# One more expert matrix loaded ahead, a halved last output product, a first gather in quarters, another choice of the top two experts, and a gate load moved behind the inversion

**Trace summary.** One profiled execution on the slowest core, in us unless ns is written; L12 is line 12 of the kernel. 1 busy time (PEld: TensorE's weight loads), 2 busy tenths in 40 slices (PEclk: granted clock), 3 DMA queues, 4 the chain that ended last, 5 costly groups with the idle time before them and its releaser, 6 DMA issues.

```text
span 823.3 us, 10554 instructions
## 1 busy us (share of the span) xinstructions
PE 633.9 (77%) x4582; PEld 393.3 (48%) x4582; DVE 175.6 (21%) x350; ACT 112.9 (14%) x244; POOL 32.5 (4%) x87
## 2 busy tenths in 40 slices
PE   5999999899999999999746646656657647656655
PEld 4888865888888888554313113213213113112111
DVE  1246566560010225244201001001001001000002
ACT  2234041142100120132000000000000000000002
POOL 5800000010000000000000000000000000000000
PEclk9999999999999999999977878868868878978878
DMA  8932520300432359755999999999999999999993
GB/s 264 378 120 104 204 103 10 147 3 26 166 118 103 110 197 390 324 191 232 429 431 425 428 430 426 427 431 427 428 431 426 429 430 426 430 428 427 431 415 149
DMA packets 36544, 244.79 MB, mean 297 GB/s; under 512 B 2542, under 2 KB 3644, under 8 KB 24732
## 3 DMA queue, kind: packets, MB, share of 16 engines
q1 hardware_dynamic: 36044, 243.31, 72.5%
q0 software_dynamic: 464, 0.94, 0.5%
HBM read 243.20 MB, written 1.05 MB: 297 GB/s over the span
## 4 chain that ended last, share of the span: by engine, by line
PE 56%; DMA 36%; SPq 3%; issue 2%; DVE 2%; ACT 1%; ACTq 0%; POOL 0%; DVEq 0%; POOLq 0%
DMA ring<-in_exp_w_dram 36%; PE ps L506 26%; PE ps L924 9%; PE ps L948 3%; PE ps L839 3%; PE ps L634 2%; SPq L316 2%; SPq L321 1%; PE ps L648 1%; PE ps L659 1%; PE ps L661 1%; PE ps L608 1%; PE ps L936 1%; PE ps L905 0%; PE ps L856 0%
## 5 line engine op out<-in xcount | busy, mean ns | idle before, releaser
L924 PE MATMUL ps<-ring,xg 128*32 128x512 f32 x384 | 134.3, 719 | 57.6 <-DMA late_scan<-in_exp_w_dram 57.6
L506 PE MATMUL ps<-hT,ring 128*128 128x256 f32 x800 | 175.0, 380 | 0.1
L924 PE MATMUL ps<-arena,xg 128*32 128x512 f32 x336 | 127.3, 728 | 57.7 <-DMA ring<-in_exp_w_dram 57.7
L506 PEld LDWEIGHTS ps<-hT,ring 128*128 128x128 f32 x800 | 151.8, 190 | 22.2 <-issue 1.3
L924 PEld LDWEIGHTS ps<-ring,xg 128*32 128x32 f32 x384 | 31.2, 130 | 107.2 <-issue 107.2
L924 PEld LDWEIGHTS ps<-arena,xg 128*32 128x32 f32 x336 | 28.6, 131 | 104.7 <-issue 104.7
L948 PE MATMUL ps<-ring,hidT 128*32 128x512 f32 x160 | 62.8, 735 | 18.6 <-DMA late_scan<-in_exp_w_dram 17.7
L948 PE MATMUL ps<-arena,hidT 128*32 128x512 f32 x176 | 62.8, 716 | 18.4 <-DMA ring<-in_exp_w_dram 18.4
L924 PE MATMUL ps<-late_mixer,xg 128*32 128x512 f32 x128 | 72.1, 728 | 0.0
L924 PE MATMUL ps<-late_scan,xg 128*32 128x512 f32 x112 | 62.1, 719 | 0.0
L1648 DVE TENSOR_TENSOR arena<-arena,ps 128x512 f32<-128x512 f32 x8 | 5.5, 687 | 263.4 <-PE ps L924 263.4
(11 more groups left out here) (335 smaller groups left out, 756.8 us busy)
## 6 DMA issues: line engine op xcount, KB each, us to landing
ring<-in_exp_w_dram SPq DMA_DIRECT2D x34, 2048.0 KB, 18.9
arena<-in_exp_w_dram SPq DMA_DIRECT2D x32, 2048.0 KB, 19.4
ring<-in_w_in_dram SPq DMA_DIRECT2D x13, 2048.0 KB, 8.5
late_mixer<-in_exp_w_dram SPq DMA_DIRECT2D x11, 2048.0 KB, 23.5
late_scan<-in_exp_w_dram SPq DMA_DIRECT2D x11, 2048.0 KB, 28.3
ring<-in_w_branch_dram SPq DMA_DIRECT2D x3, 2048.0 KB, 7.8
arena<-in_exp_w_dram SPq DMA_DIRECT2D x12, 512.0 KB, 11.4
ring<-in_w_out_dram SPq DMA_DIRECT2D x2, 2048.0 KB, 7.5
```

Of the source, the lines that this page charges most:

```text
L506: mm = pe.matmul(b[:, i * T:(i + 1) * T], w[:, k, (c0 + i) * P:(c0 + i + 1) * P], rhs[:, k, :], start=(k == 0), stop=(k == nk - 1))
L924: mm = pe.matmul(ps[strip(e), 4 + g, :], xg[b][:, k, strip(e)], w[:, k, :], start=(k == 0), stop=(k == KD - 1))
```

**Old kernel.**

- median of 3 runs: 824.51 us (824.13 to 826.43)
- profiled execution, its own time: 825.08 us
- span of the profile: 823.3 us
- PE busy: 633.9 us (77%), 4582 instructions
- DVE busy: 175.6 us (21%), 350 instructions
- ACT busy: 112.9 us (14%), 244 instructions
- POOL busy: 32.5 us (4%), 87 instructions
- read from memory: 243.20 MB, 297 GB/s over the span
- chain that ended last: PE 56%, DMA 36%, all else under 4% each

**Task.**

```python
h = rmsnorm(x, norm1_g); z = h @ w_in                     # q k v, gates, pooling, RWKV columns
y_attn, y_rwkv, y_pool = moba_attention(...), rwkv7_time_mix(...), multiscale_pool(...)
merged = sum_b sigmoid(gate_b) * (y_b @ w_branch[b])
x = x + merged @ w_out
h2 = rmsnorm(x, norm2_g)
glog = h2 @ rg_w + rg_b;  grp = argmax(glog)              # top 1 of 4 groups
elog = (h2 @ re_w + re_b) of that group                   # 8 experts
top_v, top_i = top_k(elog, 2)
wts = softmax(top_v) * softmax(glog)[grp]
x = x + sum over the two experts of wts * ((silu(h2 @ w1[e]) * (h2 @ w3[e])) @ w2[e])
out = rmsnorm(x, final_norm_g)
```

**Modification.**

- A tenth expert matrix (the second w2 of the first quad) is loaded ahead, in two halves of 1 MB: one in `blk(12, 2)`, issued behind the first quarters, and one in the place of `merged`, issued after the last output product. The chunks behind it move one place on in the ring, and SyncE's loop begins with the seventh chunk of a quad.
- `silu`, `hid`, `pos` and `wts` move out of `blk(12)` and `blk(13)`.
- The last output product (512 columns) becomes two of 256, with transposes, copies and router parts to match.
- The first gather is done in four quarters, interleaved with the quarters of the first expert product; VectorE and ScalarE copy two quarters each.
- The top two experts are found with `max` (the eight largest) and `match_replace`, in place of two rounds of maximum, first position and mask. The order of the operations behind it changes a little, and the split into first and second expert is made later.
- The load of the gate piece `gA0`, and what SyncE issues after it, waits for the fill `U_3`.
- Two copies of the inverse's diagonal blocks move from ScalarE to GpSimd.

```diff
-    plan += [("wo0", 0), ("wo1", 0), ("wo2", 0), ("x2T0", 1), ("x2T1", 1), ("rt0", 1), ("x2T2", 1), ("wo3", 0)]
-    plan += [("x2T3", 1), ("rt1", 1), ("cs", 1)]
+    plan += [("wo0", 0), ("wo1", 0), ("wo2", 0), ("x2T0", 1), ("x2T1", 1), ("wo3", 0), ("rt0", 1), ("x2T2", 1), ("x2T3", 1), ("wo4", 0)]
+    plan += [("x2T4", 1), ("rt1", 1), ("cs", 1)]
...
+        FIRST_BANKS = (6, 5, 7, 6)
+        early_half = [blk(12, 2), gm[:, 1].rearrange("p k t -> p (k t)")]
+        EARLY = 2
...
-            r = c if d == 0 and c < RING else CHUNKS * d + c - 1
+            r = c if d == 0 and c < RING else CHUNKS * d + c - EARLY
...
+                if name == "gA0":
+                    sp.wait_ge(full, FULL["U_3"])
                 sp.dma_start(piece(name), piece_src[name].rearrange("(k p) c -> p k c", p=P)).then_inc(
...
             first_quarter(2)
             first_quarter(3)
+            part_dma(sp, early_half[0], half_in[0], 2, 1, 0, 2, 0)
...
-            sp.wait_ge(full, FULL["wo3"])
+            sp.wait_ge(full, FULL["wo4"])
             matrix(0, 0, 8, 0)
-            for e in range(1, QUAD):
-                sp.wait_ge(s["first_done"], e)
+            part_dma(sp, early_half[1], half_in[1], 2, 1, 2, 4, 0)
+            for e in (2, 3):
+                sp.wait_ge(s["first_done"], e - 1)
                 matrix(0, 0, 8 + e, e)
...
+            HEAD = 6
+            sp.wait_ge(s["first_done"], 3)
+            matrix(0, 1, 0, QUAD)
+            sp.wait_ge(s["group_done"], 1)
+            matrix(0, 1, 1, QUAD + 1)
+            sp.wait_ge(s["group_done"], 2)
+            for c in range(2, HEAD):
+                matrix(0, 1, c, QUAD + c % QUAD)
...
             wait_drained(g, "T32_0", "T32_1", "T32_2", "T32_3", "at4", "at5")
+            for half in range(2):
+                rows = slice(64 * half, 64 * half + 64)
+                nc.gpsimd.tensor_copy(invT[rows, :, rows], triT[rows, :, :]).then_inc(s["diag_ok"], 1)
+            g.wait_ge(s["diag_ok"], 2)
...
-            for half in range(2):
-                wait_drained(a, "T32_0", "T32_1", "T32_2", "T32_3")
-                rows = slice(64 * half, 64 * half + 64)
-                a.activation(invT[rows, :, rows], triT[rows, :, :], ACT.Copy).then_inc(s["diag_ok"], 1)
...
-            output(1, 1, 0, 4)
+            output(3, 1, 512, 256)
             need("rwg_ok", 1)
-            router(0, 0)
-            router(0, 1)
-            x2_transposes(1, 0)
-            output(1, 1, 4, 6)
-            router(1, 0)
-            output(1, 1, 6, KD)
-            x2_transposes(1, 1)
-            router(1, 1)
+            router(0, 0, 0, 4)
+            router(1, 0, 4, 8)
+            x2_transposes(2, 1, 0, 4)
+            output(4, 1, 768, 256, 0, 4)
+            x2_transposes(3, 1, 4, 6)
+            router(2, 1, 0, 4)
+            output(4, 1, 768, 256, 4, KD)
+            router(3, 1, 4, 6)
+            x2_transposes(4, 1, 6, 8)
+            router(4, 1, 6, 8)
...
+            def first_gather(q):
+                if q == 2:
+                    wait_drained(pe, "cs")
+                if q == 3:
+                    pe.wait_ge(s["first_x0"], 1)
+                for kk in range(2):
+                    for t in range(TT):
+                        mm = pe.matmul(ps[:, FIRST_BANKS[q], kk * P:(kk + 1) * P], xhat[:, t, 2 * q + kk, :],
+                                       selp[:, t, :, :].rearrange("p e c -> p (e c)"), start=(t == 0), stop=(t == TT - 1))
+                mm.then_inc(s["first_gathered"], 1)
...
             def first_up_group():
+                first_gather(0)
                 for q in range(4):
+                    if q < 3:
+                        first_gather(q + 1)
                     pe.wait_ge(chunk_in[q], 64)
-                    if q == 2:
-                        pe.wait_ge(s["xgb_ok"], 1)
+                    pe.wait_ge(s[f"first_x{q}"], 1)
...
-                first_max(t, el2[:, t, :], NE, top1[:, t:t + 1], cand[:, t, :])
-                link(v.tensor_scalar(one1[:, t, :], cand[:, t, :], key[:, t:t + 1], None, ALU.is_equal))
-                link(v.scalar_tensor_tensor(out=el2[:, t, :], in0=one1[:, t, :], scalar=-2 * FAR, in1=el2[:, t, :],
-                                            op0=ALU.mult, op1=ALU.add))
-                first_max(t, el2[:, t, :], NE, top2[:, t:t + 1], cand[:, t, :])
-                v.scalar_tensor_tensor(out=assigned[:, t, :], in0=cand[:, t, :], scalar=key[:, t:t + 1],
-                                       in1=one1[:, t, :], op0=ALU.is_equal, op1=ALU.add).then_inc(s["cs_in"], 1)
+                link(v.max(best8[:, t, :], el2[:, t, :]))
+                link(v.tensor_copy(pair8[:, t, 0:2], best8[:, t, 0:2]))
+                link(v.match_replace(cand[:, t, :], pair8[:, t, :], el2[:, t, :], NEVER))
+                v.tensor_scalar(assigned[:, t, :], cand[:, t, :], NEVER, None, ALU.is_equal).then_inc(s["cs_in"], 1)
...
-            free(v.tensor_reduce(small[:, 54:55], bank("cs")[:, 64:96], AX.X, ALU.max), "cs")
             choose(cand, slice(0, QUAD))
+            free(v.tensor_reduce(small[:, 54:55], bank("cs")[:, 64:96], AX.X, ALU.max), "cs")
```

More of the change, by code:

```diff
@@ L33 @@
 FAR = 1e30
+NEVER = 3e38
 PIECE = 4096
@@ L166, in trunk_and_experts @@
         final_rstd = sb("final_rstd", [P, TT])
+        best8 = sb("best8", [P, TT, 8])
+        pair8 = sb("pair8", [P, TT, 8])
+        lead8 = sb("lead8", [P, TT, 8])
         ps = ctx.enter_context(nc.psum_tensor("ps", [P, 8, 512], F32))
@@ L221, in trunk_and_experts @@
         scratch = sb("scratch", [P, 512], over="hT")
-        silu, hid = blk(13)[:, 0:512], blk(13)[:, 512:1024]
-        pos = blk(12)[:, 0:TT * NPOS].rearrange("p (t n) -> p t n", t=TT)
-        wts = blk(12)[:, 512:512 + TT * NPOS].rearrange("p (t n) -> p t n", t=TT)
+        silu = sb("silu", [P, HID], over="lora_up")
+        hid = sb("hid", [P, HID], over="gate_up")
+        pos = sb("pos", [P, TT, NPOS], over="poolw")
+        wts = sb("wts", [P, TT, NPOS], over="causal")
         lg = gate_up[:, 0:TT * 36].rearrange("p (t n) -> p t n", t=TT)
@@ L241, in trunk_and_experts @@
         early_in = ctx.enter_context(nc.semaphore("early_in"))
+        half_in = [ctx.enter_context(nc.semaphore(f"half_in{n}")) for n in range(2)]
         SEMS = ("tri_ones_ok wts_ok x_in0 x_in1 par_in x_again quads_ok "
@@ L246, in trunk_and_experts @@
                 "v_ok bonin_ok ar_ok prob_ok pool_ok ysq_ok sigg_ok merged_ok xhat_ok rstd2_ok rwg_ok g2_in cs_in "
-                "scattered xga_ok xgb_ok "
+                "scattered xga_ok xgb_ok first_gathered first_x0 first_x1 first_x2 first_x3 "
                 "group_done selT_ok hid_ok hid_full hidT_ok y_ok const_ok ssq k_ok norm_ok "
@@ L290, in trunk_and_experts @@
                      "pool": "pool1", "gC0": "gC0b", "gC1": "gC1b", "pC": "pC3", "gA0": "gA0b", "gA1": "gA1b",
[L291 removed]
+                     "pA": "pA3", "gB0": "gB0b", "gB1": "gB1b", "pB": "pB3", "wo0": "wo2", "wo1": "wo4"}
         def piece(name):
@@ L364, in _, with load @@
             matrix(0, 0, 7, 3)
-            sp.wait_ge(full, FULL["wo3"])
+            sp.wait_ge(full, FULL["wo4"])
             matrix(0, 0, 8, 0)
-            for e in range(1, QUAD):
-                sp.wait_ge(s["first_done"], e)
+            part_dma(sp, early_half[1], half_in[1], 2, 1, 2, 4, 0)
+            for e in (2, 3):
+                sp.wait_ge(s["first_done"], e - 1)
                 matrix(0, 0, 8 + e, e)
-            def quad_loads(j, d, first, last=False):
+            def load(j, d, c, first):
                 i = j * 2 + d
[L373 to L384, removed]
+                sp.wait_ge(s["group_done"], i * 3 + ((c + 4) // QUAD - 2 if c < RING else 1))
+                matrix(j, d, c, sp.snap(first + c % QUAD, min_val=0, max_val=NE - 1))
+            HEAD = 6
[6 more added lines that the diff above has]
+                matrix(0, 1, c, QUAD + c % QUAD)
             sp.wait_ge(s["quads_ok"], 1)
@@ L388, in _ @@
             with sp.Fori(0, pairs) as j:
-                for d in (1, 2):
-                    quad_loads(j, d, ((j * 2 + d) % QUADS) * QUAD)
-            quad_loads(pairs, 1, NE - QUAD, last=True)
+                for d, low, high in ((1, HEAD, CHUNKS), (2, 0, CHUNKS), (3, 0, HEAD)):
+                    for c in range(low, high):
+                        load(j, d, c, ((j * 2 + d) % QUADS) * QUAD)
+            last = NE - QUAD
+            for c in range(HEAD, RING):
+                load(pairs, 1, c, last)
+            sp.wait_ge(s["group_done"], (pairs * 2 + 1) * 3 + 1)
+            for e in range(QUAD):
+                place, arrived, _ = chunk_at(pairs, 1, 8 + e // 2)
+                part_dma(sp, place, arrived, 2, last + e, 0, 2, e % 2)
+            for k in (2, 3):
+                place, arrived, _ = chunk_at(pairs, 1, 8 + k)
+                for e in range(QUAD):
+                    part_dma(sp, place, arrived, 2, last + e, k, k + 1, e)
             sp.wait_ge(s["outd_ok"], 1)
```

(149 more changed lines are left out.)

1 line of the change is left out of this document (removed).

**Forecast.** The prediction took the kernel as bound by expert weights, its end set by the stream's restart and bytes left; 4.9 + 1.9 + 1.1 + 0.2 + 1.2 + 1.4 = 10.7 us gave 813.8, put at 814.2 us, range 811.5 to 818.0.

**After the run.** Change in run time: -1.7%.

| | before | after |
|---|---|---|
| median | 824.32 us (4 runs) | 811.25 us (809.91 to 811.85, 4 runs) |
| ratio | | 0.983, 95% interval 0.9812 to 0.9848 |
| profiled execution | 825.08 us, span 823.3 us | 811.85 us, span 810.1 us |
| PE, DVE, ACT, POOL busy | 633.9, 175.6, 112.9, 32.5 us | 631.7, 175.2, 111.2, 35.2 us |
| read from memory | 243.20 MB at 297 GB/s | 243.20 MB at 301 GB/s |

A forecast was written before the change was run, and what follows sets the result against it.

The forecast's parts named there:

- the term for the trunk: Upstream of the experts: two copies handed to GpSimd remove most of TensorE's 1.6 us wait for ScalarE's attention copies, 1.4 us.
- One more matrix ahead: Expert weight stream: 2.10 MB more fetched in idle transfer time, 4.9 us less behind the restart at 428 GB/s.
- strongest case against itself: New choice operations, and TensorE stalls from GpSimd copies or later gate load, cost 5 us each: near 826 us; slower 0.02.
- The quartered gather: Before the first expert product: it begins after 16 gather matmuls, not 32, saving 1.9 us.
- The halved last product: Behind the last output product: shorter addition, transposes, copy and router steps, about 1.2 us, ScalarE's row scale becoming the later input.
- The choice of experts and slots: Behind the group mask: four operations for nine save 1.1 us; choosing slots before the reduction gives 0.2.

**Why the prediction was wrong in size.**

The prediction said 814.2 us, at most 818.0 and at least 811.5; the kernel took 811.25, and the gain was 13.1 us where 10.7 had been summed. The direction and the place (the restart of the weight stream) held. The step that failed is the term for the trunk, the part ahead of the experts. The 811.25 lies just below the range because two other misses, on the choice of experts and on the output product, hid about 1 us of that one.

**The main cause of the outcome.** The end is the time at which the expert weights' stream restarts plus the bytes left behind it. The restart came 8.38 us earlier (its load issued at 370.46 instead of 378.84 us), and the stream behind it was 4.8 us shorter (439.6 instead of 444.5 us to the end of the span). Of the 8.38, 5.1 came from the trunk, 1.8 from the quartered gather, 1.2 from the halved last product's tail and 0.55 from the choice of experts and slots, less 0.26 that the output product took more. Of the trunk's 5.1, most is the third gate's load moved out of the inversion: with that load and the 1 MB of x behind it put back alone, the kernel took 813.76 us, 2.5 more.

**One more matrix ahead: 4.9 us said, 4.8 measured.** The 2.10 MB went into transfer time that had been idle, and the stream from restart to end was shorter by their time at 428 GB/s, more closely than the profiles repeat (437.9 to 439.7 us in five of them). With only nine matrices ahead, and the waits of SyncE's loop as before, the kernel took 817.72 us, 6.5 more. The rest above 4.9 is partly a gap: with the faster start, three loads issued from 369.31 us had to last until the next at 384.00, and the transfer share fell to 0.90. The changed kernel issues a fourth at 378.06 and has no such gap. The prediction didn't see that the earlier restart needs the earlier fourth load.

**The trunk: 1.4 us said, 5.1 measured. This is the step that failed.** The prediction read the one named wait (1.6 us, for ScalarE's attention copies) and said of the third gate's load only that it had time enough behind the inversion. It asked what the later load could harm and not what the early one did harm. In the kernel before, the load of 2 MB and the 1 MB of x behind it ran at 402 GB/s during the inversion, and TensorE stood still for 2.84 us in that time, with nothing named as its releaser; then its granted clock was 0.57, and one step took 3.49 us instead of 2.03. The inversion, from the last 16 matmuls of its first stage to the first product behind the attention, took 45.21 us and now takes 39.55. With both loads put back early it took 43.11 us, and the kernel 813.76; with the gate's 2 MB alone put back, 43.75 us, and the kernel 813.95; with both loads moved in the kernel before and nothing else, 40.44 us, and the kernel 821.92, 2.9 us faster than before. With the two copies alone put back on ScalarE the inversion took 40.69 us: they are worth 1.1. So the loads are 3.6 to 4.8 us of the inversion by three profiles and 2.5 to 2.9 us by the medians. The inversion gained 5.66 us in all, and 0.55 was given back, since it began that much later in this profile.

The two measures need not agree, since a profile is one execution. The one with both loads early was the slowest of its four runs (815.41 us, median 813.76); in it the idle time was split (1.57 and 1.00 us) and the clock stayed at 1.00. In that of the kernel before with the loads moved, the inversion took 4.8 us less, but the clock fell to 0.50 at the router, and 1.25 us were lost there. Whether the loss differs as much between executions that were not profiled is not known.

The prediction's strongest case against itself did not come either. It had the new choice operations and a stall of TensorE (from the GpSimd copies or the later load) cost 5 us each. Its 10 us on top of 814.2 would be 824.2, not the 826 that it said. The choice became shorter, and the later load was the largest gain in the trunk.

**The quartered gather: 1.9 said, 1.8 measured.** From the first gather matmul to the restart, 5.75 us before (373.09 to 378.84), 3.97 after (366.49 to 370.46).

**The halved last product: 1.2 said, 1.2 measured, for another reason than given.** From the last addition to the start of the choice it was 3.44 us before and 2.24 after. The prediction held the gain to 1.2 because ScalarE's row scale would become the later input. It did not: the scale was ready at 361.32 us, and the choice began at 361.78, behind the router's matmuls (L881). That the size fits is luck. The output product above it took 0.26 us more.

```profile
361.16 0.16 DVE L1586 RECIPROCAL rstd<-small 128x1 f32<-128x1 f32 x1 [0.18 <-ACT small L1236]
...
361.78 0.26 DVE L1596 SCALAR_TENSOR_TENSOR gate_up<-ps,rstd,router_b 128x36 f32<-128x36 f32 x1 [0.45 <-PE ps L881]
```

**The choice of experts and slots: 1.1 and 0.2 said, 0.55 measured** from the start of the choice to the first gather matmul (5.26 us before, 4.71 after). The operations did become shorter, and by more than said: 3.65 us from the first to the end of the last (367.83 to 371.48), then 2.33 (361.78 to 364.11). But the matmuls that count the chosen experts stand behind the eight that start the sums with x, and TensorE was busy with those until 365.18 us, 1.07 us after the choice was done. The prediction didn't ask whether the next engine was free. Whether it would give this back to start those sums later was not tried.

**What stays open.** That the early load costs the time is shown, by runs in both directions; why TensorE stood still is read from the traces. The likeliest reading is that the next page of instructions (the piece in which they are fetched) comes late behind the weights and TensorE runs out of instructions in the inversion, where it goes through about 70 (matmuls and weight loads) in a microsecond. For it speak the runs that moved only the loads. Without any there, TensorE has no idle time of note; with 1 MB it has 0.65 us, with 2 MB 2.57, with 3 MB 1.57 and 1.00 in one profile and 2.84 in the kernel before. In each the page due there began later, at 146.5 to 148.0 us where it began at 145.0 to 145.5 in the changed kernel. All four stopped at the same point, 5.92 or 5.93 us after the inversion's start, and went on 2.1 to 3.1 us after the page began. A rival, that the weights' traffic itself slows TensorE, does not fit. In the kernel before TensorE was busy without a gap at 401 GB/s from 144 to 147.5 us, just up to its stop; and with the 1 MB alone it stood still from 148.42 us, when nothing was being moved. How the loads hold the page back is not shown, nor why 2 MB cost as much as 3. The Trainium skill, "Runtime: NRT & Kernel Launch", section "Instruction fetch mechanics", says that instructions are refilled in blocks of 16 KiB through a DMA queue of the sequencer's own, and that the cost is mostly hidden. The trace agrees on the size (0.02 MB in one packet). On the cost it doesn't, if the reading is right, where 2 or 3 MB are in flight, as 2.57 and 2.84 us were lost.

**What to carry to other kernels.**

A wait put down to "issue" on a busy engine is a thing to explain before a change is costed: look at what the transfers did in that stretch, above all where many short matmuls run. A shorter chain on one engine is worth only what the next engine is free to take. And where a stream of loads is to restart earlier, count the loads that must cover the time until the next place comes free: with nine matrices ahead three such loads left a gap of about 0.9 us.

**What the runs showed of the hardware.**

- A load that no one waits for brought TensorE to a stop: 2.84 us of idle time in the inversion with 3 MB loaded at 402 GB/s (1.57 and 1.00 in another profile with 3 MB), 2.57 with 2 MB, 0.65 with 1 MB, each time from the same point of the program on.
- A pause of 2.57 or 2.84 us was followed by a granted clock of 0.58 or 0.57 in the next 3.5 to 4 us; pauses of 1.57 and 1.00 us in one profile, and one of 0.65 in another, by none below 1.00.
- `max` over 32 elements took 0.20 us, like the reduction it replaced. `match_replace` ran as two instructions, 0.09 us to load the values and 0.18 to replace. The Trainium skill, "VectorE: DVE Perf Modes", section "Two Vector instructions with no wait between them", lists the pair as two instructions, and the trace agrees.

```profile
363.20 0.20 DVE L1604 MAX8 best<-gate_up 128x8 f32<-128x32 f32 x1
...
363.64 0.09 DVE L1606 MATCH_VALUE_LOAD gate_up<-pair,gate_up 128x8 f32 x1
363.72 0.18 DVE L1606 MATCH_REPLACE8 gate_up<-pair,gate_up 128x32 f32<-128x32 f32 x1
```
